# A hybrid decoder layer on eight cores: memory's keys and values moved into pass 1, the sample's state products moved beside its last two heads, and x loaded at its end

## The chip, the cores and the metric

The kernel runs on all 8 cores of one Trainium2 chip. Each core takes half a prompt (1024 of 2048 tokens, after a first pass over the other half where it needs its state) and 16 of the 128 sample tokens. The metric is the device time in microseconds of the slowest core.

## What is computed

One layer of a decoder: a mixer of two parallel groups (a gated linear recurrence, RG-LRU, and an mLSTM with a matrix state), cross-attention into 256 memory tokens, and an MLP with squared ReLU, each with a norm in front and an addition to x behind. Cut to what the change touches:

```python
def mem_kv(mem, w):
    mn = rmsnorm(mem, w['g_mem'])
    mk = (mn @ w['w_mk']).reshape(B, N_MEM, X_HEADS, X_HD)
    mv = (mn @ w['w_mv']).reshape(B, N_MEM, X_HEADS, X_HD)
    return mk, mv                      # outputs, and the operands of the cross-attention

# mixer of the 16 sample tokens (one step, T = 1), per token and head:
num = w_inter * (C @ q) + s * v        # C: 256x256 old state
h   = num / max(|den|, exp(-m_t))
C_new = g_state * C + g_in * outer(v, k)
y = concatenate([y_rnn, y_ml]) @ w_out
x = x + y                              # x is added first here
```

## The kernel before, in words

Everything is written by hand: five programs (TensorE, ScalarE, VectorE, GpSimd, SyncE), each a list in its own order, tied by counting semaphores. Activations lie with the features on the 128 partitions and the tokens along the free axis. Every weight is cut into blocks of 2048x256 (1 MB in bf16, read as 2 MB of float32) that GpSimd's queue loads in the order of the list `HL` (`plan_h`) into four slots `hs`; load i waits until TensorE is through with block i-4.

The stages, by the time of the profile:
- 0 to 345 us, pass 0: the other half of the prompt, for its final states alone.
- 345 to 832, pass 1: the core's own tokens, in two halves (`pr`) of two mLSTM heads each. Each half has blocks v, v, o, o (each 128 matmuls of 256 columns), u, u, the convolution, and then two heads. `head_beside` puts the eight 128-token chunks of a head among the twelve tiles of two projection blocks (x beside the even head, ge beside the odd one). A chunk i gives TensorE `chunk_states` (S, dC) ahead of the projection tile and `chunk_values` (num, inter) behind it. VectorE's `states` makes Pb and C32 from them and the next chunk's gv, then `of_x`/`of_ge` takes the projection, then `outputs` makes ndv. `head_end` of a head comes in the next head, or behind the last one.
- 832 to 1138, a mixed stage. VectorE and ScalarE work off the last four of the eight channel groups of the recurrence: `taps` and `cast` (VectorE), two gate products (TensorE), `lru_all` (ScalarE: two tanh, two exponentials, a root, with table loads), `lru` (two products, the scan, the product with gel), `lru_out` (ScalarE), `lru_squares` (VectorE); group cg+1's `lru_r` waits for group cg's `lru_squares`. The sample's small operations lie between. Besides: memory's norm (memT, mn, msum, mrep, mcol), its 8 key and 8 value blocks on TensorE, their evictions into ost with stores, and copies into mkT and mvt for the attention. And `old_state`: for each of 16 tokens, 8 products of Ct (1 MB, the old state) with qR, the token's query replicated to all partitions (512 KB by DMA), reduced into CqT. Ct and qR have two slots each, and SyncE's queue asks for token n once token n-2 is done, between stores of memory's keys and values. Last, x is loaded into X (four loads of 2 MB), whose buffer lies over Ct, memT, ost and others, and so after them.
- 1138 to 1250, the output projection (`out`, 8 blocks, 768 matmuls), then the cross-attention to 1654 and the MLP to the end, which also reads the old states again and stores the new ones.

SyncE's queue is one list in order: a wait in it holds everything behind it.

Of the kernel before, what the change touches and what calls it, by code (L numbers as in the profile page):

```python
# [85 lines left out]
def build_program(known, found):  # L86
# [54 lines left out]
    with ExitStack() as es:  # L141
# [9 lines left out]
        in_mem = tally("in_mem")  # L151
# [7 lines left out]
        out_misc, out_bm, out_sl, out_n = tally("out_misc"), tally("out_bm"), tally("out_sl"), tally("out_n")  # L159
        out_state, out_pC = tally("out_state"), tally("out_pC")  # L160
# [6 lines left out]
        END = 229312  # L167
# [36 lines left out]
        zf = pm.put("zf", [NS], F32, parts=4)  # L204
        R0 = pm.at
# [74 lines left out]
        p = Plan(nc, R12, off_A)  # L280
        Ct = [p.put("Ct", [8, 256], F32) for _ in range(2)]
        qR = [p.put("qR", [1024], F32) for _ in range(2)]
        jk, jk2 = p.put("jk", [256], F32), p.put("jk2", [256], F32)
        nS, hN, pS, CqT = [p.put(n, [8, NS], F32) for n in ("nS", "hN", "pS", "CqT")]
        smR = p.put("smR", [4, NS], F32)
        gS = [p.put("gS", [4, NS], F32) for _ in range(10)]
        p = Plan(nc, R12 + 8192, R12 + 16384)
# [3 lines left out]

        p = Plan(nc, off_A, off_B)
        memT = p.put("memT", [16, 256], F32)
        mn = p.put("mn", [16, 256], BF16)
        ost = [p.put("ost", [2, 256], F32) for _ in range(4)]
        p = Plan(nc, off_RM, off_RM + 4096)
        mrep, mcol = p.put("mrep", [256], F32), p.put("mcol", [2], F32)
# [41 lines left out]
        for pr in range(2):  # L339
            plan_in(0, "x", 0, pr * 2, pr * 2 + 1)  # L340
            plan_in(0, "v", 12, pr * 2, pr * 2 + 1)
            plan_in(0, "u", 8, pr * 2, pr * 2 + 1)
        plan_h((1, "g"), w_g_d)
        for pr in range(2):
            plan_in(1, "v", 12, pr * 2, pr * 2 + 1)
            plan_in(1, "o", 16, pr * 2, pr * 2 + 1)
            plan_in(1, "u", 8, pr * 2, pr * 2 + 1)
            plan_in(1, "x", 0, pr * 2, pr * 2 + 1)
            plan_in(1, "ge", 4, pr * 2, pr * 2 + 1)
        for j in range(8):  # L350
            plan_h(("mk", j), w_mk_d[j])
        for j in range(8):
            plan_h(("mv", j), w_mv_d[j])
# [46 lines left out]
        def tensor_program(e):  # L400
# [160 lines left out]

            def values(nm, blk, gates=None, last=None):
# [57 lines left out]
            def head_beside(h, nm, of, last=None):  # L620
# [4 lines left out]
                for blk in (h // 2 * 2, h // 2 * 2 + 1):  # L625
# [15 lines left out]
                    PE.note("h", hi)  # L641

            for pr in range(2):
                if pr == 0:
                    values("v", 0)
                    values("v", 1)
                    values("o", 0)
                    values("o", 1)
                else:
                    values("v", 2, gates=0, last=1)  # L650
                    values("v", 3, gates=1)
                    values("o", 2)
                    values("o", 3)
                for blk in (pr * 2, pr * 2 + 1):
# [8 lines left out]
                    PE.note("h", hi)  # L663
                convolution(1, pr)
# [50 lines left out]

            def mem_keys(jb):
                slot, hi = h_in(("mk", jb))
                b = take(acc, ("mk", jb), DVE, "mk", jb)
                for j in range(2):
                    for c in range(16):  # L720
                        t = e.matmul(PS[:, b, j * 256:(j + 1) * 256], slot[:, c, j * 128:(j + 1) * 128], mn[:, c, :], start=c == 0, stop=c == 15)
                t.then_inc(PE.sem, PE.up("mk", jb))
                PE.note("h", hi)

            def mem_values(jb):
                slot, hi = h_in(("mv", jb))
                b = take(acc, ("mv", jb), ACT, "mv", jb)
                for i in range(2):
                    for c in range(16):
                        t = e.matmul(PS[:, b, i * 256:(i + 1) * 256], mn[:, c, i * 128:(i + 1) * 128], slot[:, c, :], start=c == 0, stop=c == 15)  # L730
                t.then_inc(PE.sem, PE.up("mv", jb))
                PE.note("h", hi)
            e.wait_ge(DVE.sem, DVE.at("mn"))
            for jb in range(3):
                mem_keys(jb)
            e.wait_ge(ACT.sem, ACT.at("msq"))
            b = take(aux, "msum", ACT, "mrep")
            for c in range(16):
                t = e.matmul(PS[:, b, 0:256], onesf[:, :], memT[:, c, :], start=c == 0, stop=c == 15)
            t.then_inc(PE.sem, PE.up("msum"))  # L740
            lru_gates(1, 5)
            mem_keys(3)

            e.wait_ge(DVE.sem, DVE.at("mrep"))
            b = take(aux, "mcol", DVE, "mcol")
            for i in range(2):
                t = e.matmul(PS[:, b, i:i + 1], mrep[:, i * 128:(i + 1) * 128], idf[:, 0:1], start=True, stop=True)
            t.then_inc(PE.sem, PE.up("mcol"))
            mem_keys(4)
            mem_keys(5)  # L750

# [4 lines left out]
            mem_keys(6)  # L756
            mem_keys(7)
            lru_gates(1, 7)
            for jb in range(8):
                mem_values(jb)  # L760
# [207 lines left out]
        def scalar_program(e):  # L968
# [337 lines left out]
            for jb in range(3):  # L1306
                key_copy(jb)
# [1201 lines left out]
```

## Time and profile before

| | us |
|---|---|
| median of 3 runs | 2684.87 |
| lowest, highest | 2606.71, 2880.71 |
| the profiled execution | 2624.28 |
| its span, slowest core (core 6) | 2622.7 |
| spans of the eight cores | 2591.3 to 2622.7 |

| engine | busy us | share of the span |
|---|---|---|
| TensorE (PE) | 2137.7 | 82% |
| VectorE (DVE) | 1046.9 | 40% |
| ScalarE (ACT) | 730.4 | 28% |
| GpSimd (POOL) | 136.9 | 5% |

A share over the whole span mixes stages with different limits, so the stages are read one by one: in which of them TensorE stands, and for what. "PEclk" or "granted clock" is the mean clock that TensorE was given, as a share of full speed. A product "jk<-Ct,qR" is named by its outputs and inputs; L1875 is a line of the kernel.

### The profile page before, as it was taken

How to read it: one execution, taken by the hardware profiler on the slowest of the kernel's cores; microseconds unless marked ns; L12 is line 12 of the kernel's file. 1: busy time of each engine (PE TensorE's matmuls, PEld its weight loads, DVE VectorE, ACT ScalarE, POOL GpSimd, SP SyncE). 2: the span in 40 equal slices, each digit the busy share in tenths (PEclk: the TensorE clock that was granted, in tenths of full speed). 3: DMA queues.
4: the chain of work that ended last, by engine and by line, in shares of the span. 5: the costliest groups of instructions: out<-in, count | busy, mean ns of one | idle time of the engine just before them, and what ended most of it. 6: DMA issues, size and time to landing. Idle time of an engine off the chain costs nothing.

```text
span 2622.7 us, 37871 instructions; the slowest of 8 cores (2591.3 to 2622.7 us)
## 1 busy us (share of the span) xinstructions
PE 2137.7 (82%) x14146; PEld 1388.1 (53%) x14146; DVE 1046.9 (40%) x2062; ACT 730.4 (28%) x1224; POOL 136.9 (5%) x242
## 2 busy tenths in 40 slices
PE   2678889879886623079998589999999999999992
PEld 0344567557444522046665246666666666666661
DVE  2574751454345743447432123432232223223335
ACT  2363842445534531013111123330031023003210
POOL 2001020100000000000000000000000000000000
PEclk9799999977897866589998789999999999999996
DMA  9452524112213889754488994475467447536516
GB/s 171 103 99 59 107 39 80 33 33 49 52 33 76 156 198 197 192 144 77 80 141 148 169 183 84 81 176 116 79 145 162 81 98 168 121 69 157 113 33 130
DMA packets 110748, 290.71 MB, mean 111 GB/s; under 512 B 18394, under 2 KB 79066, under 8 KB 88282
## 3 DMA queue, kind: packets, MB, share of 16 engines
q0 software_dynamic: 32480, 178.27, 39.5%
q1 hardware_dynamic: 78090, 110.02, 14.8%
q8 instruction: 118, 1.93, 0.3%
q14 instruction: 60, 0.49, 0.1%
HBM read 435.29 MB, written 31.23 MB: 178 GB/s over the span
## 4 chain that ended last, share of the span: by engine, by line
PE 68%; DMA 12%; DVE 9%; ACT 5%; issue 4%; SPq 2%; DVEq 0%; ACTq 0%; POOLq 0%
PE ps L949 17%; PE ps L963 17%; PE ps L432 9%; PE ps L440 5%; PE ps L802 5%; PE ps L935 4%; PE ps L783 4%; DMA qR<-qk_rows 3%; DMA hs<-cv 1%; DMA xss<-xT 1%; DVE jk L1875 1%; DVE X L2203 1%; PE ps L475 1%; DMA xst<-xT 1%; DMA hs<-w_cq 1%
## 5 line engine op out<-in xcount | busy, mean ns | idle before, releaser
L949 PE MATMUL ps<-hq,hs 128*128 128x347 bf16 (+1 forms) x3072 | 456.6, 313 | 3.9 <-DVE tmp L2176 3.9
L963 PE MATMUL ps<-hG,hs 128*128 128x347 bf16 (+1 forms) x3072 | 453.8, 311 | 0.0
L949 PEld LDWEIGHTS ps<-hq,hs 128*128 128x128 bf16 x3072 | 301.4, 98 | 158.7 <-issue 4.5
L963 PEld LDWEIGHTS ps<-hG,hs 128*128 128x128 bf16 x3072 | 300.5, 98 | 152.6
L432 PE MATMUL ps<-xg,hs 128*128 128x347 bf16 (+2 forms) x1616 | 300.6, 348 | 13.3 <-DVE rtail L1489 13.3
L1414 ACT ACTIVATE hG<-tmp 128x347 bf16<-128x347 f32 (+1 forms) x192 | 94.5, 493 | 647.8 <-DVE tmp L2176 647.8
L432 PEld LDWEIGHTS ps<-xg,hs 128*128 128x128 bf16 x1616 | 164.5, 102 | 134.2 <-issue 16.7
L440 PE MATMUL ps<-hs,xg 128*128 128x256 bf16 x1536 | 189.4, 290 | 6.0 <-ACT ogt L1066 3.3
L2176 DVE SCALAR_TENSOR_TENSOR tmp<-ps,nsum 128x347 f32<-128x347 f32 (+1 forms) x192 | 99.2, 517 | 232.1 <-PE ps L949 231.4
L2189 DVE TENSOR_TENSOR X<-X,ps 128x347 f32<-128x347 f32 x144 | 74.3, 516 | 259.3 <-PE ps L963 259.3
L440 PEld LDWEIGHTS ps<-hs,xg 128*128 128x128 bf16 x1536 | 158.7, 104 | 35.6 <-issue 8.0
L802 PE MATMUL ps<-hq,hs 128*128 128x347 bf16 (+1 forms) x768 | 121.5, 323 | 14.5 <-DMA hs<-w_cq 10.7
L783 PE MATMUL ps<-yT,hs 128*128 128x347 bf16 (+1 forms) x768 | 117.7, 318 | 15.0 <-DVE tmp L2039 13.0
L935 PE MATMUL ps<-qc,hs 128*128 128x347 bf16 (+1 forms) x768 | 115.4, 315 | 2.8 <-DMA hs<-w_co 2.8
L802 PEld LDWEIGHTS ps<-hq,hs 128*128 128x128 bf16 x768 | 77.2, 101 | 58.6 <-issue 16.7
L783 PEld LDWEIGHTS ps<-yT,hs 128*128 128x128 bf16 x768 | 76.4, 100 | 56.2 <-issue 15.6
L935 PEld LDWEIGHTS ps<-qc,hs 128*128 128x128 bf16 x768 | 75.7, 99 | 42.2 <-issue 2.9
L1875 DVE SCALAR_TENSOR_TENSOR jk<-Ct,qR 128x256 f32<-128x256 f32 x128 | 54.4, 425 | 100.7 <-DMA qR<-qk_rows 88.4
L1337 ACT ACTIVATE hq<-X,prm 128x1040 bf16<-128x1040 f32 x32 | 37.2, 1162 | 186.2 <-DVE X L2045 100.8
L2184 DVE SCALAR_TENSOR_TENSOR Cu<-Cu,wi_s,tC 128x256 f32<-128x256 f32 x128 | 56.7, 483 | 71.3 <-ACT tC L1423 71.0
L730 PE MATMUL ps<-hs,mn 128*128 128x256 bf16 x256 | 37.2, 319 | 51.8 <-ACT ost L1271 46.7
L1333 ACT ACTIVATE sqf<-X 128x1040 f32<-128x1040 f32 x48 | 51.3, 1069 | 97.1 <-DVE nsum L2023 84.5
(373 smaller groups left out, 2164.2 us busy)
## 6 DMA issues: line engine op xcount, KB each, us to landing
hs<-w_in POOLq DMA_DIRECT2D x32, 1024.0 KB, 9.2
hs<-w_up POOLq DMA_DIRECT2D x32, 1024.0 KB, 8.1
hs<-w_down POOLq DMA_DIRECT2D x32, 1024.0 KB, 9.5
Ct<-s_C SPq DMA_DIRECT2D x16, 1024.0 KB, 13.3
hs<-ck POOLq DMA_DIRECT2D x16, 1024.0 KB, 10.9
hs<-cv POOLq DMA_DIRECT2D x16, 1024.0 KB, 20.0
Cu<-s_C SPq DMA_DIRECT2D x16, 1024.0 KB, 7.1
o_sC<-Cu SPq DMA_DIRECT2D x16, 1024.0 KB, 10.4
```

The costliest lines, as they stand in the source:

```text
L432: t = e.matmul(PS[:, b, 0:n], slot[:, c, j * 128:(j + 1) * 128], xg(q)[:, c, t0:t0 + n], start=c == 0, stop=c == 15)
L440: t = e.matmul(PS[:, b, i2 * 256:(i2 + 1) * 256], xg(q)[:, c, t0:t0 + 128], slot[:, c, :], start=c == 0, stop=c == 15)
L783: t = e.matmul(PS[:, b, 0:n], slot[:, c, j * 128:(j + 1) * 128], yT[:, c, t0:t0 + n], start=c % 8 == 0, stop=c % 8 == 7)
L802: t = e.matmul(PS[:, b, 0:n], slot[:, c, j * 128:(j + 1) * 128], hq[:, c, t0:t0 + n], start=c == 0, stop=c == 15)
L935: t = e.matmul(PS[:, b, 0:n], slot[:, c, j * 128:(j + 1) * 128], qc[:, c, t0:t0 + n], start=c == 0, stop=c == 15)
L949: t = e.matmul(PS[:, b, 0:n], slot[:, c, j * 128:(j + 1) * 128], hq[:, c, t0:t0 + n], start=c == 0, stop=c == 15)
L963: t = e.matmul(PS[:, b, 0:n], slot[:, c, j * 128:(j + 1) * 128], hG[:, c, t0:t0 + n], start=c == 0, stop=c == 15)
L1414: e.activation(hG[:, m, t0:t0 + n], tmp[k % 3][:, 0:n], AF.Square).then_inc(ACT.sem, ACT.up("hG", g, m, ti))
L1875: t = e.scalar_tensor_tensor(jk2[:, :], Ct[s2][:, hv, :], 1.0, qR[s2][:, h * 256:(h + 1) * 256], op0=ALU.mult, op1=ALU.mult, accum_out=CqT ...
L2176: e.scalar_tensor_tensor(tmp[k % 3][:, 0:n], PS[:, pacc.bank(("up", g, m, ti)), 0:n], 0.0, nsum[:, t0:t0 + n], op0=ALU.max, op1=ALU.mult). ...
L2184: e.scalar_tensor_tensor(Cu[s2][:, hv, :], Cu[s2][:, hv, :], wi_s[:, hv // 2, tok:tok + 1], tC[u][:, :], op0=ALU.mult, op1=ALU.add).then_i ...
L2189: e.tensor_tensor(X[:, m, t0:t0 + n], X[:, m, t0:t0 + n], PS[:, pacc.bank(("dn", g, m, ti)), 0:n], ALU.add).then_inc(DVE.sem, DVE.up("dn", ...
```

## The change

Nothing that is computed changes. By parts:

1. Memory's blocks go from behind pass 1 among the blocks of its first half: two key blocks after each of v0, v1, o0 (and o1), two value blocks after u0 and u1, one after each of the four x and ge blocks of heads 0 and 1. memT is loaded right after pass 0 in two halves into the place of pass 0's input; its squares and norm come with v0. The bf16 copies into mkT and mvt go: their place still holds wqb, wkb and C32. Instead GpSimd's queue reads both back from the outputs in HBM once the mixer is done (behind the load of output block 3), and the first scores wait for that.
2. The products with the old states go beside heads 2 and 3: 32 half tokens (two heads of a token each: Ct 512 KB, qR 256 KB, again two slots), one after each chunk's outputs and two after each third tile. The wait of each product for the one before goes, as it now writes in place.
3. Buffers of the sample's tail go into the place of wqb, wkb and C32, so srcS, h0S, nS and smR are loaded after the last product and after C32's store. That frees X's place: x is loaded from the end of pass 1 on.
4. The order of the tail on VectorE and ScalarE is new: lru(1,4) before cast(1,5), the sample's output (hN, hsq, yS) between groups 6 and 7.

```diff
+        beside = {("v", 0): (("mk", 0), ("mk", 1)), ("v", 1): (("mk", 2), ("mk", 3)), ("o", 0): (("mk", 4), ("mk", 5)), ("o", 1): (("mk", 6), ("mk", 7)),
+                  ("u", 0): (("mv", 0), ("mv", 1)), ("u", 1): (("mv", 2), ("mv", 3)), ("x", 0): (("mv", 4),), ("x", 1): (("mv", 5),), ("ge", 0): (("mv", 6),), ("ge", 1): (("mv", 7),)}
@@ TensorE
+            def mem_blocks(nm, blk):
+                for kv, jb in beside[(nm, blk)]:
...
+                    slot, hi = h_in((kv, jb))
+                    b = take(acc, (kv, jb), DVE if kv == "mk" else ACT, kv, jb)
...
                 if pr == 0:
                     values("v", 0)
+                    mem_norm()
+                    mem_blocks("v", 0)
+                    mem_columns()
                     values("v", 1)
+                    mem_blocks("v", 1)
...
             def prompt_scores(h):
                 e.wait_ge(DVE.sem, DVE.at("cq", h * 4 + 3, 2))
+                if h == 0:
+                    e.wait_ge(in_kv.sem, in_kv.at())
@@ VectorE
+            def old_state(n):
+                tok, hp = divmod(n, 2)
+                e.wait_ge(in_C[n % 2].sem, in_C[n % 2].at(n))
+                e.wait_ge(in_R[n % 2].sem, in_R[n % 2].at("q", n))
...
+                for q4 in range(4):
+                    C_q = Ct[n % 2][:, q4, :]
+                    e.scalar_tensor_tensor(C_q, C_q, 1.0, qR[n % 2][:, q4 // 2 * 256:q4 // 2 * 256 + 256], op0=ALU.mult, op1=ALU.mult, accum_out=CqT[:, hp * 4 + q4, tok:tok + 1]).then_inc(DVE.sem, DVE.up())
...
                             if k % 3 < 2 and k > 0:
                                 outputs(h, k // 3 * 2 + k % 3)
+                            if h > 1:
+                                for n in ((k // 3 * 4 + k % 3,) if k % 3 < 2 else (k // 3 * 4 + 2, k // 3 * 4 + 3)):
+                                    old_state((h - 2) * 16 + n)
@@ GpSimd
+                if i == HI[("out", 3)]:
+                    for t in out_mem:
+                        e.wait_ge(t.sem, t.at("end"))
+                    e.wait_ge(DVE.sem, DVE.at("yS"))
...
+                    e.dma_start(out=mkT[:, :, :], in_=omk_d).then_inc(in_kv.sem, in_kv.up(by=16))
+                    e.dma_start(out=mvt[:, :, :], in_=omv_d.rearrange("(i p) n -> p i n", p=128)).then_inc(in_kv.sem, in_kv.up(by=16))
@@ SyncE
             e.wait_ge(PE.sem, PE.at("pass 0"))
+            for half in range(2):
+                e.dma_start(out=memT[half][:, :, :], in_=mem_d[:, half * 8:half * 8 + 8, :]).then_inc(in_mem[half].sem, in_mem[half].up(by=16))
...
+            for n in range(2 * NS):
+                tok, hp = divmod(n, 2)
+                if n > 1:
+                    e.wait_ge(DVE.sem, DVE.at("Cq", n - 2))
+                e.dma_start(out=qR[n % 2][:, :], in_=qk_d[tok, 0, hp * 512:hp * 512 + 512].partition_broadcast(128)).then_inc(in_R[n % 2].sem, in_R[n % 2].up("q", n, by=16))
+                e.dma_start(out=Ct[n % 2][:, :, :], in_=sC_d[tok, hp * 2:hp * 2 + 2].rearrange("h (vh p) k -> p (h vh) k", p=128)).then_inc(in_C[n % 2].sem, in_C[n % 2].up(n, by=16))
+            e.wait_ge(DVE.sem, DVE.at("C32", 1, 3, 7))
+            e.wait_ge(ACT.sem, ACT.at("Cb", 3, 7))
+            e.dma_start(out=opC_d, in_=C32[:, :, :, :]).then_inc(out_pC.sem, out_pC.up(by=16))
...
             e.wait_ge(PE.sem, PE.at("pass 1"))
+            e.wait_ge(DVE.sem, DVE.at("Cq", 2 * NS - 1))
             for dst, srcd in ((srcS[:, :, :, :], src_d), (h0S[:, :, :], sh_d)):
...
+            load_X(0)
+            load_X(1)
             e.wait_ge(DVE.sem, DVE.at("ytk", 3, 1))
+            load_X(2)
+            e.wait_ge(DVE.sem, DVE.at("xcb", 1, 4))
+            load_X(3)
```

## Rows read from the trace of the kernel before

**Rows 1.** The cores, spans and mean granted clocks.
```profile
core 6: 2622.7 us, clock 0.899
```

**Rows 2.** Stage, us, then PE, PEld, DVE, ACT, POOL busy, clock, DMA share, GB/s.
```profile
370.00:455.00 85.00, 85.00 (x771) 66.17 (x769) 18.33 (x37) 21.37 (x41) 15.90 (x22) 0.99 0.39 72
455.00:590.00 135.00, 111.62 (x720) 71.81 (x720) 67.08 (x177) 57.39 (x127) 11.46 (x20) 0.85 0.18 34
723.00:830.00 107.00, 89.63 (x564) 56.22 (x561) 55.27 (x153) 42.27 (x92) 2.12 (x4) 0.89 0.17 31
842.00:1138.00 296.00, 98.66 (x646) 73.61 (x646) 137.25 (x367) 75.51 (x111) 8.46 (x16) 0.66 0.84 197
1400.00:1500.00 100.00, 68.81 (x400) 38.48 (x398) 21.40 (x52) 16.06 (x49) 8.90 (x17) 0.83 0.95 158
```

**Rows 3.** The chain in order of time: start us, us, what.
```profile
914.91 23.45 DMA qR<-qk_rows
...
1059.97 12.72 DMA o_mv<-ost
1086.27 9.19 DMA qR<-qk_rows
1100.32 7.10 DMA qR<-qk_rows
1116.89 20.50 DMA X<-xT
1138.36 108.94 PE ps L783 x720
```

**Rows 4.** The waits, 832 to 1138: who for whom, us, times, longest.
```profile
DVE jk L1875 <- DMA qR<-qk_rows: 88.4, 10, 26.9
```

**Rows 5.** Groups of instructions, 842 to 1138: xcount | busy us, mean ns | idle before.
```profile
L1532 DVE SCALAR_TENSOR_TENSOR xc<-xrb,prm,xc 128x1024 f32<-128x1024 bf16 x12 | 15.4, 1285 | 1.3
L1548 DVE TENSOR_TENSOR_SCAN ii<-rr,hcar,mu 128x1024 f32<-128x1024 f32 x4 | 9.4, 2350 | 0.4
L1991 DVE RECIPROCAL ssum<-ssum 128x347 f32<-128x347 f32 (+1 forms) x3 | 6.7, 2284 | 11.3 <-ACT ssum L1323 11.3
L1024 ACT ACT_TABLE_LOAD x4 | 5.1, 1283 | 14.0 <-DVE ssum L1560 9.6 <-PE ps L456 4.4
L1033 ACT ACTIVATE mu<-rr,cols 128x1024 f32<-128x1024 f32 x4 | 5.0, 1250 | 0.0
```

**Rows 6.** Pieces in order of time: start us, us, what.
```profile
375.17 13.99 PE ps L440 x128
...
841.98 0.81 DVE L1529 TENSOR_SCALAR xc<-xrb,prm 128x1024 f32<-128x1024 bf16 x1
...
873.69 7.14 PE L739 MATMUL ps<-memT,onesf 128*128 128x256 f32 x32 [0.63 <-ACT gS L1284]
...
962.03 1.15 ACT L1043 ACTIVATE yT<-ii,prm 128x1024 bf16<-128x1024 f32 x1 [35.18 <-DVE ii L1553]
...
990.70 1.15 ACT L1043 ACTIVATE yT<-ii,prm 128x1024 bf16<-128x1024 f32 x1 [12.16 <-DVE ii L1553]
...
1116.63 8.75 PE L783 MATMUL ps<-yT,hs 128*128 128x347 bf16 x48 [2.05 <-DVE yT L2013]
```

**Rows 7.** A product with Ct in time order; DMA issues: KB, median us to landing.
```profile
909.89 0.43 DVE L1875 SCALAR_TENSOR_TENSOR jk<-Ct,qR 128x256 f32<-128x256 f32 x1
910.25 0.08 DVE L1875 DVE_READ_ACCUMULATOR jk<-Ct,qR 128x1 f32 x1
910.43 0.43 DVE L1875 SCALAR_TENSOR_TENSOR jk<-Ct,qR 128x256 f32<-128x256 f32 x1
...
qR<-qk_rows SPq DMA_DIRECT2D x16, 512.0 KB, 15.7
...
o_smc<-uS SPq DMA_DIRECT2D x1, 64.0 KB, 2.7
```

**Rows 8.** A group of instructions on DVE, 723 to 830 (heads 2 and 3).
```profile
L1708 DVE TENSOR_TENSOR Eh<-Eh,m 128x512 bf16<-128x512 bf16 x4 | 2.8, 692 | 38.6 <-ACT Eh L1141 38.6
```

More of the change, by code:

```diff
@@ L150, in build_program @@
         in_xs, in_bm, in_ns, in_ss = tally("in_xs"), tally("in_bm"), tally("in_ns"), tally("in_ss")
-        in_mem = tally("in_mem")
+        in_mem = [tally("in_mem%d" % i) for i in range(2)]
+        in_kv = tally("in_kv")
         in_C = [tally("in_C%d" % i) for i in range(2)]
@@ L204, in build_program @@
         zf = pm.put("zf", [NS], F32, parts=4)
+        mcol = pm.put("mcol", [2], F32)
         R0 = pm.at
@@ L290, in build_program @@
         xcbS = p.put("xcbS", [8, NS], BF16)
[L292 to L297, printed above, removed]
+        jk = p.put("jk", [256], F32)
+        hN, pS = [p.put(n, [8, NS], F32) for n in ("hN", "pS")]
+        p = Plan(nc, off_mv, off_lw)
+        nS = p.put("nS", [8, NS], F32)
+        smR = p.put("smR", [4, NS], F32)
+        gS = [p.put("gS", [4, NS], F32) for _ in range(10)]
         p = Plan(nc, R12, END)
@@ L714, in tensor_program @@
             t.then_inc(PE.sem, PE.up("riS"))
[L716 to L740, printed above, removed]
-            lru_gates(1, 5)
[L742 to L750, printed above, removed]
+            lru_gates(1, 5)
             e.wait_ge(DVE.sem, DVE.at("qkn"))
@@ L755, in tensor_program @@
             lru_gates(1, 6)
-            mem_keys(6)
-            mem_keys(7)
             lru_gates(1, 7)
-            for jb in range(8):
-                mem_values(jb)
-            PE.note("mem end")
+            e.wait_ge(DVE.sem, DVE.at("hsq"))
+            b = take(aux, "hsq", DVE, "hms")
+            e.matmul(PS[:, b, 0:128], onesf[:, :], pS[:, :, :].rearrange("p c t -> p (c t)"), start=True, stop=True).then_inc(PE.sem, PE.up("hsq"))
             e.wait_ge(DVE.sem, DVE.at("lru", 1, 7))
@@ L1204, in scalar_program @@
                     gate_rows(1)
-                    for ip in range(4):
-                        values(1, 0, ip)
+                    values(1, 0, 0)
+                    mem_squares(0)
+                    values(1, 0, 1)
+                    mem_squares(1)
+                    values(1, 0, 2)
+                    values(1, 0, 3)
+                    mem_root()
                     gate_exps(1)
@@ L1212, in scalar_program @@
                             out_gate(blk, ip)
+                    for jb in range(4):
+                        mem_values(jb)
                 else:
```

313 lines of the change are left out of this document (140 added, 173 removed).

## Prediction

> **What bounds the kernel now.** I read the cores first: the slowest, core 6, has a span of 2622.7 us [rows 1]; the profiled execution took 2624.3 us, 1.6 us more than its span. Then the stages [rows 2]. From 1138 to the end TensorE (PE) is busy or waits for weights, and the change leaves that part alone. Before it, in the first half of pass 1 (370 to 455), PE has no gap: 85.0 of 85 us. Between the end of pass 1's heads and the first matmul of the output projection (842 to 1138) PE is busy for only 98.7 of 296 us. This stage is the subject. The chain of waits [rows 3] shows what it hangs on: the landing of the replicated rows q (qR) that each token's product with its old state needs, stores of memory's values, then the load of x, which waits for buffers that lie under all of this. The waits say it in a sum [rows 4]: VectorE (DVE) stood 88.4 us for qR, in ten waits. So it is a latency stage: two slots, one transfer behind the other, in a stretch where the DMA share is 0.84.
>
> **What leaves that stage, and what stays.** Three things leave: the 16 blocks of memory's keys and values, the 128 products with Ct, and the wait for x. Left is one chain through DVE and ScalarE (ACT): the last four groups of the recurrence with the sample's small operations between them. I rebuild it from the durations of [rows 5], starting at 842.0 where taps(4) start [rows 6]. Durations of DVE's other operations on 1024 columns are near those shown (1.2 us a product, 0.7 a cast), those of the sample's small ones 0.3, a pitch of 0.4 where one waits for the other.
> - Group 4: four taps and the cast, 0.8+3x1.3+0.7, with gaps 5.8 us. The sample's convolution (nine small operations, 3.4) and the two copies of zS (0.7) free the bank that the gates' second half needs; before, that waited behind mn. ACT then has a tanh pair, two exponentials, a table and a root: 1.3+2.5+1.3+1.1, with the gate matmul 7.2. DVE's two products, the scan and the gate product after it: 1.2+2.4+0.2+1.2, with gaps 5.3. Sum 22.
> - Group 5: the order written down puts cast, riS, jk and taps(6) ahead of its start, and ACT has rS, aS, mS with two table loads: 11.4. ACT's round (table, r, i, two exponentials, table, root) is 8.6, DVE's 5.3. Sum 25.
> - Group 6: cast, nS, the sums of qk and taps(7) stand ahead of lru_squares(5): 11.4, then 8.6 and 5.3. Sum 25.
> - Group 7: cast, the hN products and squares, 4.7, then 8.6 and 5.3. Sum 19.
> - The end: lru_out 2.1, squares 1.3, PE's sums and ACT's roots 2.5, three reciprocals 3x2.28 = 6.8. Sum 13.
>
> Together 104 us in place of 296.4 (842.0 to 1138.4). But before 1138.4 PE had already run the first 48 of the 768 output matmuls and then stood for x [rows 6]; the other 720 took 108.9 us [rows 3], so these 48 are 7 us that come back. **185 saved**. Bounds: nothing but the rounds themselves (2.1+1.3+8.6+5.3 = 17.3 each) gives 22+3x17.3+13 = 87; the slowest undisturbed round seen, from ACT's lru_out at 962.03 to the next at 990.70 [rows 6], gives 22+3x28.7+13 = 121. So 168 to 202.
>
> What could be late there: srcS and h0S are now asked for after the last product, nS and smR after C32's 1 MB store has landed. The heads' end still holds head_end(3) and taps(4), some 15 us, so they are there by 851. x (four loads, 8.3 MB) starts at the end of the last head, and not at 1108. The last landed 20.5 us after its issue in the old place [rows 3]; four of these one after the other are 82 us, inside 104, so I put x at nothing; with the cover gone it would cost up to 20. in_kv (4 MB read, 2 MB written) stands in POOL's queue behind out block 3 and ahead of out block 4, and waits for yS. Block 4's slot is free only after block 0's 14 us, and the first use of mkT is some 150 us later. Nothing as well.
>
> **Memory's blocks in pass 1.** PE has no gap there, so they cost their full time. A block is 32 matmuls of 256 columns. The chain has 128 such in 13.99 us [rows 6], so 3.5 each at a granted clock of 0.99: 16 make 56. The sum of squares (L739, 32 pieces in float32) moves too, 7.1 [rows 6], and mcol 0.5. Four of the blocks lie beside heads 0 and 1, where the granted clock is 0.85 [rows 2]: 3 more. **67 added**; bounds 62 (heads' gaps swallow some) and 85 (clock at 0.8 all through, 56/0.8+8+7 of small waits). ACT and DVE are busy 21 and 18 of 85 us there, so evictions (0.7 us a key block, 0.9 a value block) hide, as do mn and the two squares (4.4 and 3.6 in one piece before). On SP's queue memT goes ahead of bufM, and the sixteen 256 KB stores ahead of uS's store; rowqk comes at 715 and finds them done. POOL's diagonals start one block earlier.
>
> Do the weights keep up? A round is now one block of 14.2 and two of 3.5: 7.1 us a load. At 1400 to 1500, with a DMA share of 0.95, POOL issued 17 such loads, 5.9 us each [rows 2]. And three other blocks, 21 us, always lie between the release of a slot and its use. It fits, at 83% of what that stretch shows.
>
> **The products beside heads 2 and 3.** Each is 425 ns and an accumulator read of 83, and with the wait between them 538 apart (909.89 to 910.43) [rows 7]. As the change drops that wait I take 0.44: a half token of four is 1.75 us, 32 make 56 (69 at the old spacing). Is there room? In 723 to 830 DVE is busy 55.3 of 107 [rows 2], so it looks half empty, though 38.6 of its idle time are waits for the first Eh of a half head [rows 8]. DVE holds PE's next work: Pb, gv and C32 of chunk i+1 stand behind the products of chunk i, and PE can't write num before Pb. With 2.5 (states, with the two C32 of 0.48 each, and outputs) + 0.5 (of_x) + 1.75 a chunk's step goes to 4.75 us, past PE's 3.0, and the step without a chunk, with two halves, to 4.0. DVE becomes the bound: 55+56 = 111.
>
> Then the transfers. 32 halves go through two slots, and where two halves stand together the second is asked for only after the half before them, (0.5+1.75) ahead of its use. Ct and qR of a whole token, 1.5 MB, landed 7.1 and 9.2 us after the issue in the stretch with least traffic [rows 3]. A half lies between 3.6 (all in proportion) and 7.1 (no gain by size); I take 5.0, with 0.9 of issue. Wait 3.6, eight times, of which the last of each head hides behind the next head's queries and behind head_squares(3): 6x3.6 = 21. Of the old idle time the starts stay (first Eh of each head, head_end(2)): about 20. So 111+21+20 = 152, plus 5 for a lower clock of PE, against 107: **50 added**, bounds 20 (no waits, 0.44 spacing, idle filled) and 95 (0.54 spacing +13, a landing of 8 us +24, clock +8).
>
> The Trainium skill (DMA: Bandwidth & Descriptors, Anatomy of one DMA) gives a fixed cost of some 2 us a transfer besides one in proportion to the bytes, which speaks against halving the transfers. The trace agrees that there is such a floor: uS's store of 64 KB took 2.7 us [rows 7]. By the page's fit a half pair would land in 3.8 us, an estimate; the eight waits would be 2.4 each and the sum 7 us less.
>
> **The sum.** 2622.7 - 185 + 67 + 50 = 2554.7 of span; with 1.6 around it **2556 us**. The median of the three runs shown is 2684.9, their lowest 2606.7: the profiled execution is 0.7% above the lowest and 2.3% below the median, so I count from the profile.
>
> **The rivals.**
> A. *The ring sets the pace of heads 2 and 3.* If a half lands as slowly as a token did over the whole old stage, 15.7 us for qR [rows 7], two slots give 16x(15.7+1.75) = 279 us against 107: +172, and 2622.7-185+67+172+1.6 = **2678**, slower than before. It is worse than before from a landing of 12.3 us on (118 us added). For it: s_C, qR's replication and the w_in loads run on all cores at once. Against it: the share in this stage is 0.17 now, while the 15.7 comes from one of 0.84. Chance 0.06.
> B. *The heads swallow more than I think*: landing 8 to 10 us, or both PE and DVE in each other's way. 16x(9+1.75) = 172, plus 20 of starts: +85, so **2591**. For it: w_in's 1 MB loads fall in between. Against it: the 7.1 of [rows 3]. Chance 0.17.
> C. *Weights or the clock set pass 1's first half.* If a load takes 8.5 us with memT and the stores beside it, 18 loads lose 1.4 each, 25 us; the same price has a clock of 0.8 with waits: **2581**. For it: 72 GB/s at share 0.39 becomes twice that. Chance 0.09.
> D. *The products fill idle time.* DVE's idle 51.7 of 107 us takes nearly all of them, heads +15: **2521**. Against it: the order in DVE's queue. Chance 0.08.
> E. The forecast, within its bounds. Chance 0.60.
>
> **How the numbers follow.** 2% of 2624 is 52, so under 2572 is faster; about 2% is what a measurement of this kernel can tell from no change. E lies from 2525 to 2590: 0.50 of its 0.60 below 2572, the rest above. With D's 0.08 and 0.02 each of B and C that is faster 0.62. Slower (over 2676) is A, 0.06. Within 2%: 0.32. The range runs from D's side, 2512, over C and B to 2615; it leaves out A and the ends of D and B. The likeliest case's own range is 2525 to 2590.
>
> **What the next profile would show.** Right: from taps(4) to the first output matmul 95 to 120 us with no DMA in the chain; PE gapless in the first half with three blocks per 21 us; DVE in heads 2 and 3 over 0.7 busy, its largest wait a DMA of Ct or qR of 2 to 5 us, eight times. Wrong: heads 2 and 3 over 200 us together, or PE waiting for hs in the first half, or X or in_kv as releaser of the output or the first scores. I would be wrong most cheaply on the landing of a half.

## The result, and the profile after

The changed kernel takes 2564.2 us in the median of its runs (2560.5 to 2787.6), the profiled execution 2562.0; the ratio to the kernel before is 0.9835, with an interval of 0.9806 to 0.9864. So it is faster, by 1.6%, which is inside the 2% of "no change". The forecast, 2556, is 6 us off the profiled execution, but it was counted down from one of 2624.3, and the gain of 68 us that it stood for was in truth one of 43 to 45. Whole times need care: in the execution of 2787.6 the cores of one die had a clock of 0.83, and in some of the kernels below several cores reach queries(2) some 10 to 20 us later than the others, at a lower clock in places that no edit touches (most of it in pass 0, 0.80 in place of 0.93), so I compare stage by stage.

The cores first, of the changed kernel (slowest: core 1) and then core 1 of the kernel before, which is not its slowest:

```profile
core 1: 2560.5 us, clock 0.916
```

```profile
core 1: 2605.5 us, clock 0.904
```

"queries(2)" below is the first matmul of head 2's queries, and a stage's border. From the windows of the kernel before, core 1's and core 6's way to it (stage, us, PE, PEld, DVE, ACT, POOL busy, clock, DMA share, GB/s):

```profile
540.00:700.00 160.00, 133.48 (x1074) 97.58 (x1073) 84.49 (x143) 82.33 (x132) 4.55 (x8) 0.91 0.29 54
...
540.00:714.00 174.00, 156.41 (x1113) 108.34 (x1112) 84.03 (x142) 83.31 (x134) 4.42 (x8) 0.78 0.27 50
```

Core 6, from which the prediction counted, had a granted clock of 0.78 in this stretch and core 1 one of 0.91; core 6 came to queries(2) 12 us later. Like for like, core 1 went from 2605.5 to 2560.5: 45 us less. That is the base to judge the terms by.

The changed kernel's stages, from the windows (columns as above):

```profile
372.00:494.00 122.00, 122.00 (x1107) 102.83 (x1105) 21.32 (x44) 20.39 (x39) 9.04 (x17) 1.00 0.93 156
777.00:960.00 183.00, 103.47 (x568) 61.58 (x566) 97.25 (x399) 45.05 (x104) 2.11 (x4) 0.75 0.65 165
971.00:1073.00 102.00, 14.30 (x50) 5.93 (x47) 69.74 (x99) 54.19 (x68) 1.24 (x2) 0.50 0.25 80
```

The first answers to pass 1's first half in [rows 2]: still no gap on PE, and the DMA share has gone from 0.39 to 0.93. The second is heads 2 and 3: PE busy for 103 of 183 us where it was 89.6 of 107. The third is what is left of the old 296 us. The borders of the stages, in order of time (start us, us, what):

```profile
342.19 1.99 PE L427 MATMUL ps<-nrep,onesf 128*128 128x347 f32 x6 [1.24 <-DVE C L1639]
...
769.51 2.08 PE L619 MATMUL ps<-uc,wqb 128*128 128x512 bf16 x8
...
970.63 0.81 DVE L1533 TENSOR_SCALAR xc<-xrb,prm 128x1024 f32<-128x1024 bf16 x1
...
1073.58 6.59 PE L790 MATMUL ps<-yT,hs 128*128 128x347 bf16 x32 [5.39 <-DVE ssum L2011]
```

And the same borders on core 1 before, in order of time, then a piece of its chain:

```profile
702.76 1.47 PE L581 MATMUL ps<-uc,wqb 128*128 128x512 bf16 x6
...
829.78 0.81 DVE L1529 TENSOR_SCALAR xc<-xrb,prm 128x1024 f32<-128x1024 bf16 x1
...
1129.68 108.84 PE ps L783 x720
```

| core 1, stage | before | after | difference | forecast |
|---|---|---|---|---|
| start to queries(2) | 702.8 | 769.5 | +66.7 | +67 |
| queries(2) to taps(4) | 127.0 | 201.1 | +74.1 | +50 |
| taps(4) to the output's matmuls (less the 7 us of the 48 that ran early) | 292.9 | 103.0 | -189.9 | -185 |
| the output's matmuls and all behind | 1482.8 | 1486.9 | +4.1 | 0 |
| sum | 2605.5 | 2560.5 | -45.0 | -68 |

Of 23 us that are missing, 24 are in one line, heads 2 and 3; the last two lines miss their forecasts by 5 and 4 in opposite directions. The other cores say the same: core by core heads 2 and 3 grew by 68 to 76 us, and the way to queries(2) by 59 to 67 on the six cores whose clock was not lowered in the profile of the kernel before.

What ended the waits in heads 2 and 3 is in the waits of DVE, and in one of PE's, from 770 to 971 (who for whom, us, times, longest):

```profile
DVE Ct L1772 <- DMA Ct<-s_C: 62.4, 13, 11.1
DVE Eh L1712 <- ACT Eh L1153: 20.5, 1, 20.5
...
PE ps L642 <- DVE gv L1705: 48.9, 6, 13.9
```

PE stood for what DVE has to make behind the products (gv), and for no weights. The prediction had six waits of DVE for Ct of 3.6 us, 21 us. There are thirteen, 62.4 us. The DMA issues (KB, median us to landing) and, in order of time, POOL's issues, then DVE's wait before the second of the two halves that stand together, eight in all:

```profile
Ct<-s_C SPq DMA_DIRECT2D x32, 512.0 KB, 6.0
...
qR<-qk_rows SPq DMA_DIRECT2D x32, 256.0 KB, 4.9
```

```profile
808.71 0.53 POOL L2211 DMA_DIRECT2D hs<-w_out  x1 [61.11 <-PE ps L438]
851.80 0.53 POOL L2211 DMA_DIRECT2D hs<-w_out  x1 [42.57 <-PE ps L619]
907.33 0.53 POOL L2211 DMA_DIRECT2D hs<-w_out  x1 [55.00 <-PE ps L438]
947.38 0.53 POOL L2211 DMA_DIRECT2D hs<-w_out  x1 [39.52 <-PE ps L438]
```

```profile
798.71 0.43 DVE L1772 SCALAR_TENSOR_TENSOR Ct<-Ct,qR 128x256 f32<-128x256 f32 x1 [5.64 <-DMA Ct<-s_C]
...
823.06 0.42 DVE L1772 SCALAR_TENSOR_TENSOR Ct<-Ct,qR 128x256 f32<-128x256 f32 x1 [11.09 <-DMA Ct<-s_C]
840.58 0.43 DVE L1772 SCALAR_TENSOR_TENSOR Ct<-Ct,qR 128x256 f32<-128x256 f32 x1 [3.96 <-DMA Ct<-s_C]
...
864.93 0.43 DVE L1772 SCALAR_TENSOR_TENSOR Ct<-Ct,qR 128x256 f32<-128x256 f32 x1 [10.93 <-DMA Ct<-s_C]
...
896.99 0.43 DVE L1772 SCALAR_TENSOR_TENSOR Ct<-Ct,qR 128x256 f32<-128x256 f32 x1 [4.17 <-DMA Ct<-s_C]
...
918.93 0.42 DVE L1772 SCALAR_TENSOR_TENSOR Ct<-Ct,qR 128x256 f32<-128x256 f32 x1 [8.53 <-DMA Ct<-s_C]
...
936.16 0.42 DVE L1772 SCALAR_TENSOR_TENSOR Ct<-Ct,qR 128x256 f32<-128x256 f32 x1 [2.85 <-DMA Ct<-s_C]
...
960.16 0.42 DVE L1772 SCALAR_TENSOR_TENSOR Ct<-Ct,qR 128x256 f32<-128x256 f32 x1 [9.87 <-DMA Ct<-s_C]
```

These eight sum to 57.0 us; the other five waits, before the first half of a pair, sum to 5.3. The eight are of two kinds: four of 2.9 to 5.6 us (16.6 together), and four of 8.5 to 11.1 (40.4), each behind the issue of a 1 MB load of the output's weights (808.71, 851.80, 907.33 and 947.38). The chain holds three of these four, with 14.01, 11.23 and 12.42 us of Ct's landing; the one before 864.93 lies together with head 3's queries and is not in it. That gave the theories.

### The profile page after: what moved, and what is told of

It is laid out like the page before. It is cut to its first block, busy times and chain, and to the rows that moved or that the text cites. A ratio compares the mean times of both kernels' runs of the same rounds, so it can differ in the third digit from the quotient of the medians.

```text
span 2560.5 us, 37801 instructions; the slowest of 8 cores (2545.3 to 2560.5 us)
## 1 busy us (share of the span) xinstructions
PE 2119.1 (83%) x14146; PEld 1378.6 (54%) x14146; DVE 1035.7 (40%) x2063; ACT 722.9 (28%) x1202; POOL 142.9 (6%) x244
## 4 chain that ended last, share of the span: by engine, by line
PE 71%; DVE 10%; DMA 8%; ACT 5%; issue 4%; SPq 0%; DVEq 0%; ACTq 0%; POOLq 0%
PE ps L958 18%; PE ps L972 18%; PE ps L438 8%; PE ps L790 4%; PE ps L944 4%; PE ps L809 4%; PE ps L446 4%; DMA Ct<-s_C 2%; DMA hs<-cv 2%; DMA xss<-xT 1%; DVE xc L1536 1%; DVE ii L1552 1%; PE ps L594 1%; PE ps L596 1%; DVE X L2202 1%
## 5 line engine op out<-in xcount | busy, mean ns | idle before, releaser
L446 PE MATMUL ps<-hs,xg 128*128 128x256 bf16 x1536 | 178.8, 280 | 9.5 <-ACT ogt L1078 6.3
L446 PEld LDWEIGHTS ps<-hs,xg 128*128 128x128 bf16 x1536 | 153.5, 100 | 33.9 <-issue 11.2
L809 PE MATMUL ps<-hq,hs 128*128 128x347 bf16 (+1 forms) x768 | 119.5, 319 | 14.7 <-DMA hs<-w_cq 10.1
L462 PE MATMUL ps<-xcb,lwab 128*128 128x512 bf16 x32 | 11.6, 450 | 80.7 <-DVE xcb L1542 27.0
L1772 DVE SCALAR_TENSOR_TENSOR Ct<-Ct,qR 128x256 f32<-128x256 f32 x128 | 46.6, 421 | 62.4 <-DMA Ct<-s_C 62.4
## 6 DMA issues: line engine op xcount, KB each, us to landing
o_sC<-Cu SPq DMA_DIRECT2D x16, 1024.0 KB, 10.1
```

The costliest lines, as they stand in the source:

```text
L446: t = e.matmul(PS[:, b, i2 * 256:(i2 + 1) * 256], xg(q)[:, c, t0:t0 + 128], slot[:, c, :], start=c == 0, stop=c == 15)
L809: t = e.matmul(PS[:, b, 0:n], slot[:, c, j * 128:(j + 1) * 128], hq[:, c, t0:t0 + n], start=c == 0, stop=c == 15)
```

## The experiments

The two slots of Ct and qR are called the ring: a half is asked for when the half two before it is done. **Theory 1**: DVE's work is sized right or too high, and what was missed are waits for transfers; **1a** because of the weight loads beside them, **1b** because two slots are too few for the landing. **Theory 2**: DVE and PE, which wait for each other across the products, lose the time, and the waits only fill it.

**No loads.** All but the first two loads of Ct and of qR are left out, so the output differs. The products stay; a wait for the product two before replaces the wait for the transfer.

```diff
+                if n < 2:
                     e.wait_ge(in_C[n % 2].sem, in_C[n % 2].at(n))
                     e.wait_ge(in_R[n % 2].sem, in_R[n % 2].at("q", n))
+                else:
+                    e.wait_ge(DVE.sem, DVE.at("Cq", n - 2))
...
                 if n > 1:
-                    e.wait_ge(DVE.sem, DVE.at("Cq", n - 2))
+                    break
```

> Only the first two halves of Ct and qR are loaded; the other 30 loads of each are left out and the products read what lies in the slots, so the output differs. DVE's products stay. In the changed kernel the stretch from queries(2) to taps(4) took 201 us and DVE waited 62 us in it for Ct. Theory 1 (the waits for the transfers are what the forecast missed, the work of the products on DVE is sized right): the stretch falls by 45 to 62 us, to 139 to 156, and the time to 2500 to 2517. Theory 2 (DVE's and PE's exchange over the products behind which Pb and num stand is the cost; the waits only fill time that would be lost anyway): it falls by less than 20, time over 2542.

Measured: 2502.9 us in its one run. Queries(2) to taps(4) took 139.8 us on the slowest core, in place of 201.1. The window of the stretch, and its largest wait of DVE:

```profile
770.00:910.00 140.00, 97.23 (x609) 58.55 (x608) 103.85 (x424) 54.05 (x122) 2.12 (x4) 0.90 0.27 61
```

```profile
DVE Eh L1712 <- ACT Eh L1153: 31.0, 3, 20.5
```

Theory 2 falls: with the waits gone 61 us are gone from the stretch too, 59 from the whole time. That this is nearly the sum of the thirteen waits, 62.4, is in part chance: where the changed kernel has its 10.93 before 864.93, this one has a wait of 9.59 for Eh, so that one cost little, and the others cost more than their own length. The run takes away the traffic along with the waits, and the clock in the stretch rose; but PE had waited there for DVE and for no weights, so the landing is what stood in the way.

The run also prices the products: the stretch is only 12.8 us longer than without any (127.0), though they keep DVE busy for 44.5 us (1.39 a half, below). The rest went into DVE's idle time.

**Output weights held, and a third slot, each alone.** In the first, POOL's queue waits before the output's first block until the last product has run; in the second, half n goes to slot n % 3 in place of n % 2, the third lying in space that is free then (two more waits in SyncE's queue see to that).

```diff
                 if i >= NH:
                     e.wait_ge(PE.sem, PE.at("h", i - NH))
+                if i == HI[("out", 0)]:
+                    e.wait_ge(DVE.sem, DVE.at("Cq", 2 * NS - 1))
```

```diff
-        Ct = [p.put("Ct", [4, 256], F32) for _ in range(2)]
+        Ct = [p.put("Ct", [4, 256], F32) for _ in range(2)] + [Plan(nc, R0 + 2080 * 14, R0 + 2080 * 16).put("Ct", [4, 256], F32)]
...
-                if n > 1:
-                    e.wait_ge(DVE.sem, DVE.at("Cq", n - 2))
...
+                if n == 2:
+                    e.wait_ge(out_bm.sem, out_bm.at())
+                if n > 2:
+                    e.wait_ge(DVE.sem, DVE.at("Cq", n - 3))
+                if n == NS + 1:
+                    e.wait_ge(PE.sem, PE.at("kt", 1, 3, 3))
```

> The four 1 MB loads of the output projection's first weights are held until the last product has run; in the changed kernel the longest waits for Ct (9.9 to 14.0 us) coincide with the four. They are then late in no stage: the first of them is needed some 100 us later. Theory 1a (these loads beside the halves make the long waits): the four long waits fall to the others' 4 to 6 us, 4 x 6 = 24 us less, time 2532 to 2545. Theory 1b (two slots and the landing of a half, whatever runs beside it): within 5 us of 2562.

> A third slot for Ct and qR, so that a half is asked for one half earlier; nothing else changes. A slot's round with two is product 1.4 + issue 0.9 + landing 6.0 = 8.3 us for two halves, 4.2 a half, 133 us for 32; with three 2.8 a half. Theory 1b (slots and landing): waits for Ct fall from 62 to under 25 us, time 2520 to 2535. Theory 1a (the weight loads alone): three slots shorten each of the four long waits by the 2 to 5 us of earlier asking only, time 2540 to 2555. Theory 2: under 10 us.

Measured: held 2545.7 us (ratio to the kernel before 0.9765, 0.9730 to 0.9800), third slot 2536.3 (0.9720, 0.9689 to 0.9750). DVE's waits in the first:

```profile
DVE Ct L1772 <- DMA Ct<-s_C: 39.7, 13, 6.4
```

its waits where the four long ones were (halves 7, 15, 23 and 31),

```profile
816.13 0.42 DVE L1772 SCALAR_TENSOR_TENSOR Ct<-Ct,qR 128x256 f32<-128x256 f32 x1 [3.18 <-DMA Ct<-s_C]
...
851.18 0.43 DVE L1772 SCALAR_TENSOR_TENSOR Ct<-Ct,qR 128x256 f32<-128x256 f32 x1 [4.54 <-DMA Ct<-s_C]
...
899.97 0.43 DVE L1772 SCALAR_TENSOR_TENSOR Ct<-Ct,qR 128x256 f32<-128x256 f32 x1 [2.92 <-DMA Ct<-s_C]
...
933.90 0.42 DVE L1772 SCALAR_TENSOR_TENSOR Ct<-Ct,qR 128x256 f32<-128x256 f32 x1 [2.96 <-DMA Ct<-s_C]
```

and waits and DMA issues in the second:

```profile
DVE Ct L1776 <- DMA Ct<-s_C: 33.0, 14, 6.6
...
Ct<-s_C SPq DMA_DIRECT2D x32, 512.0 KB, 8.6
```

The stretch is 176.4 us with the loads held and 170.4 with the third slot. Theories 1a and 1b both hold in part. Holding takes away the long waits (the longest falls from 11.1 to 6.4 us, the sum by 22.7) and leaves thirteen short ones; the eight before the second half of a pair are now 2.9 to 6.4 us, 4.0 in the mean. The third slot takes 29 off the sum, though the landing has risen from 6.0 to 8.6: more transfers at a time, each slower, so not the 37 and more that I expected of it. Both times came out 1 us above the ranges given for the theories, 2532 to 2545 and 2520 to 2535.

**One half a tile.** The order is the only thing that changes.

```diff
-                                for n in ((k // 3 * 4 + k % 3,) if k % 3 < 2 else (k // 3 * 4 + 2, k // 3 * 4 + 3)):
+                                for n in ((k,) if k < 11 else (11, 12, 13, 14, 15)):
```

> One half behind each of the first 11 tiles of a head and the last five behind the twelfth, in place of one, one, two. If the pairs of halves side by side make the short waits, the eight pairs lose them (8 x 4 = 32 us) and the five at a head's end cost four waits of 4 to 6 us each, of which head 2's lie behind head 3's queries: time 2540 to 2555. If the ring of two slots as a whole sets the pace (4.2 us a half), the order matters little: within 8 us of 2562. Worse than 2570 if the head's end is where nothing covers them.

Measured: 2560.2 us (ratio 0.9811, 0.9780 to 0.9841); the stretch 196.6.

```profile
DVE Ct L1772 <- DMA Ct<-s_C: 63.7, 22, 7.6
```

The same 63 us, now in 22 pieces. The pairs are the place of the waits in the changed kernel, but not their cause: taken apart, they hand most of the loss on to other halves. Something is won by it, all the same: in the mean of the eight cores the stretch is 192.6 us in place of 197.7.

**Both remedies, and both with the spread order.** No new edit.

> The third slot and the held output weights together. Alone they took 17 us (held loads) and 26 us (third slot) from the 2562. If they remove different waits (a long one beside each weight load, short ones where two halves stand side by side), they add: 2562 - 43 = 2519, and DVE waits for Ct under 20 us. If both only give the same waits more air, the sum is that of the better one: 2530 to 2536.

> As the kernel with the third slot and the held weights, and one half behind each of a head's first 11 tiles, five behind the twelfth. With three slots the single halves are spaced wider than a slot needs; the five at the end cost two or three waits of some 5 us. If the pairs still cost waits, 5 to 12 us less than the kernel with slots and held loads; if not, 0 to 10 us more.

Measured: 2529.1 us (0.9677, 0.9633 to 0.9721) and 2535.0 (0.9678, 0.9638 to 0.9719), with lowest times of 2521.7 and 2522.4. The stretch is 158.8 and 156.4, the waits of the two:

```profile
DVE Ct L1776 <- DMA Ct<-s_C: 21.5, 13, 4.6
```

```profile
DVE Ct L1776 <- DMA Ct<-s_C: 25.5, 14, 3.2
```

From 201.1, holding alone is 24.7 and the slot alone 30.7; together 42.3 and not 55.4: they share some of the waits, so the outcome lies between the two that were written down. The order adds nothing that the times can tell; in the mean of the eight cores it takes the stretch from 156.7 to 153.2. In both the end of the recurrence took longer, 107.0 and 105.9 us in place of 103.0; the last experiment follows that up.

**No q rows.** The replicated rows are loaded for the first two halves only, and all products read those.

```diff
+                if n < 2:
                     e.wait_ge(in_R[n % 2].sem, in_R[n % 2].at("q", n))
...
+                if n < 2:
                     e.dma_start(out=qR[n % 2][:, :], in_=qk_d[tok, 0, hp * 512:hp * 512 + 512].partition_broadcast(128)).then_inc(in_R[n % 2].sem, in_R[n % 2].up("q", n, by=16))
```

> Two slots as in the changed kernel; of the replicated q rows only the first two are loaded (the products read those again, so the output differs), Ct's 32 halves all are. A third of the ring's bytes and half of its transfers are gone. If the landing of Ct is set by the bytes in flight (replication included), it falls from 6.0 to 4 to 4.6 us, the waits from 62 to 30 to 45 us and the time to 2535 to 2545. If it is set by the 512 KB transfer itself, the landing stays over 5.3 and the time over 2550.

Measured: 2541.5 us in its one run, the stretch 163.8 on the slowest core.

```profile
DVE Ct L1773 <- DMA Ct<-s_C: 27.9, 10, 4.8
...
Ct<-s_C SPq DMA_DIRECT2D x32, 512.0 KB, 4.5
```

Ct's landing falls from 6.0 to 4.5 us: a quarter of it was the 256 KB of q beside it. The waits fell to 28, below the 30 that I gave. So the landing goes by what is in flight together, which agrees with the rise by the third slot and with the shorter waits when the weights are held. Whether the bytes of q or the number of transfers weigh more is not separated here: the run takes away both.

**Memory's matmuls twice.** Each block's products are formed twice into the same bank, `for j in (0, 1, 0, 1)`.

> The matmuls of the 16 blocks of memory's keys and values are done twice over into the same bank, with the loads as they are. If the blocks cost their full time on TensorE and the weight loads hide behind it, pass 1 up to queries(2) grows by 16 x 3.5 = 56 us, 52 to 62, and the time to 2614 to 2624. If the loads had a part in the 66 us that the blocks added there (weights, not TensorE, as the bound), the second set fills time that is now a wait, and it grows by less than 45.

Measured: 2619.4 us in its one run, +57.4 against the profiled 2562.0 (core 3: queries(2) at 826.0 in place of 769.5 of the changed kernel's slowest). In the chain a pair of blocks has its double length, and nothing comes between:

```profile
380.40 13.97 PE ps L594 x128
394.71 13.99 PE ps L446 x128
409.50 13.99 PE ps L594 x128
```

So TensorE alone set the price of memory's blocks, 3.5 us each, 56 of the 66 us, and their loads had no part in that. Most of the rest is the sum of squares of the norm, 7.0 us in the changed kernel's chain.

**x loaded late.** The first load of x waits for the recurrence's last group.

```diff
+            e.wait_ge(DVE.sem, DVE.at("lru", 1, 7))
             load_X(0)
```

> The changed kernel, but the four loads of x are issued only behind the recurrence's last group, some 14 us ahead of the output projection, in place of 110 us ahead. In the changed kernel they landed 5.6, 12.4 and 16.6 us after their issue with the last heads' end beside them. If x at the end of the heads only took away a wait of the old place (the step put it at nothing, up to 20 us with the cover gone), the first of the four lands about when the output's first bank wants it and the time is 2562 to 2582. If even 14 us are cover enough, within 3 us of 2562: then the early loads are worth nothing by themselves, and the stage was shortened by the other two parts.

Measured: 2584.4 us (0.9864, 0.9765 to 0.9963). Its chain:

```profile
1076.02 26.79 DMA X<-xT
...
1103.64 6.47 PE ps L790 x31
```

The output ran 48 matmuls and stood, as in the old kernel. From the first output matmul to the end its slowest core needs 1498.3 us against 1486.9: 11 us is what x's place is worth there, inside the "up to 20" of the prediction. On six others it is 6 to 13 us, on core 6 less than 1. The issues at 1074.6 to 1076.0 stand 8 to 9 us ahead of the first output matmul, not the 14 that I gave, and the last load takes 27 us to land; 9 us are no cover. The rest of the 22 is not x's: this core reached queries(2) 15 us later, and heads 2 and 3 gave 4 of them back.

**Memory's matmuls as filler in the tail.** 512 matmuls of 256 columns behind the gates' of the last four groups, first on data that is there, then on memory's weight blocks, loaded again.

```diff
+            def fill(cg):
...
+                for jb in range(4):
+                    for j in range(2):
+                        for c in range(16):
+                            e.matmul(PS[:, jb % 3, j * 256:(j + 1) * 256], lwxb[:, c % 8, :], lwab[:, c % 4 * 2:c % 4 * 2 + 2, :].rearrange("p a b -> p (a b)"), start=c == 0, stop=c == 15)
             lru_gates(1, 4)
+            fill(4)
```

> The changed kernel with 512 more matmuls of 256 columns, as many as memory's 16 blocks have, four blocks' worth behind the gate matmuls of each of the last four groups; their result is not used. TensorE is busy for 14.3 of 102 us there at a granted clock of 0.50. In pass 1's first half the 16 blocks cost 57 us. If TensorE's idle time takes them, the stretch from taps(4) to the first output matmul grows from 103 to under 118 us, time under 2577: then the blocks were moved to the dearer place. If the clock stays at 0.50, a round's four blocks take 28 us against a round of 25, and the gate matmuls of the next group stand behind them: the stretch goes to 125 to 160 us, time 2584 to 2620.

> The changed kernel with memory's 16 weight blocks loaded a second time and 512 matmuls of 256 columns run on them behind the gate matmuls of the last four groups, result not used; without the loads the same matmuls made the stretch from taps(4) to the first output matmul 106.3 us in place of 103.0, the time 2562. Four of the loads take the slots that the output's first weights held; 12 more and four of the output's follow in the stretch, 16 MB beside x's 8.3 MB, some 250 GB/s over 100 us, where pass 1's first half moved 156 and the busiest fortieth of the span 296. If the loads hide too, the stretch is under 112 us and the time under 2570: memory's blocks would cost under 10 us here against 57 in pass 1's first half. If 1 MB takes over 7 us beside x, the gates' matmuls of the next group wait behind a block: 16 x 7 = 112 to 16 x 9 = 144 us of stretch, time 2571 to 2603.

Measured: without loads the profiled execution is 2562.2 us, the changed kernel's within 0.3; taps(4) to the first output matmul took 106.0 (105.7 to 106.8 over the eight cores). With loads 2583.8 us (0.9890, 0.9848 to 0.9932), and 110 to 115 us over the eight cores (the slowest of them also reached queries(2) 17 us later, which is most of its time over 2562). The two windows:

```profile
971.00:1073.00 102.00, 70.02 (x554) 56.21 (x554) 66.94 (x97) 53.24 (x67) 1.24 (x2) 0.82 0.24 72
```

```profile
965.00:1085.00 120.00, 66.22 (x537) 52.64 (x538) 69.83 (x116) 56.80 (x74) 7.94 (x15) 0.84 1.00 208
```

The clock did not stay at 0.50: it was granted at 0.82 over the stretch, with 70 us of work on it in place of 14, and 128 fillers took 14.1 to 15.9 us, 60 in all. So the matmuls of all of memory cost 3 us here, against 57 in pass 1's first half. With the loads the DMA share is 1.00 and the stretch 7 to 12 us longer than 103, which lies across the border of the two outcomes that I had written down (under 9, and 9 to 41). An estimate from these two numbers is that memory's blocks behind the heads, as before, but with x early, would save some 57 - 12 = 45 us. It leaves out their norm, evictions and stores, and such a kernel was not built, as memory's normed input would need 8 KB a partition up to the end of the recurrence.

**Weights held a little longer.** In the kernel with slots, spread order and held weights the chain named a small load, that of m:

```profile
916.49 19.23 DMA smR<-s_m
```

Here POOL also waits for `in_ns`, which n and m raise.

> The kernel with the third slot, the spread halves and the held weights, with the weights held until the sample's n and m have landed too. In the kernels that hold the weights the stretch from taps(4) to the output took 105.5 to 107 us in place of 103.0, and in one of them the chain ran through the load of m (20 us, with 1 MB weight loads beside it). If that is what the 3 us are, the stretch is 103 to 103.5 again and the time 2 to 3 us under the kernel without it: 2515 to 2525. If x beside the weights is at fault, it stays at 105 to 107.

Measured: 2537.1 us (0.9661, 0.9565 to 0.9756), lowest 2515.0, which no other kernel that leaves nothing out reached. The stretch to the output is 103.0 on all eight cores again, queries(2) to taps(4) 150.3 to 155.4. Its cores' spans:

```profile
core 4: 2506.6 us, clock 0.922
...
core 7: 2526.7 us, clock 0.912
```

The load of m, 2.8 us in the changed kernel, took 19.2 beside 1 MB weight loads and takes 3.4 here. x beside the weights is not at fault. The time that I had given, 2515 to 2525, holds for the lowest execution and not for the median: in the profiled one six of the cores reached queries(2) 11 to 17 us later than in the changed kernel's slowest, at a clock of 0.80 in pass 0, and the two that did not, 4 and 5, have spans of 2506.6 and 2510.1. This version is faster than both kernels, by 3.4% against the one before.

## Why the prediction was wrong, point by point

- **The tail**: right. 103.0 us against the rebuilt 104, on every core; no DMA in its chain, x and in_kv waited for by nobody in it. The rebuilding from durations of single groups carried. How much of the 190 us each of the three parts brought was not run, but for x's place (11 us).
- **Memory's blocks, +67**: right. +66.7 on core 1, 59 to 67 on the cores that can be compared. That they cost their full time on PE, and the loads nothing, was shown by doubling the matmuls (+57 for 56); the weights kept up at a DMA share of 0.93. Rival C did not come.
- **Products beside heads 2 and 3, +50**: this is the step that failed; it was +74. Two of its terms missed, in opposite directions.
  - *The ring waits, "6x3.6 = 21"*: without them the stretch is 61 us shorter, and the profile has 62.4 us of them. Their place was right: 57.0 us lie before the second half of the eight pairs. What failed is the size of half of them. I had set the output weights' four 1 MB loads on POOL's queue at nothing, without a reason; in their company the wait was 10.1 us in the mean in place of 3.6, 26 us more for the four, and 25 us of the stretch went when they were held. The other four were 4.2 in the mean, near the 3.6, and with the weights held all eight were 4.0. The five short waits before a pair's first half, 5.3 us, I had not counted. Of the two that I had let hide at a head's end, head 2's did (before 864.93), head 3's (9.87) did not: the chain holds 12.42 us of Ct's landing from 947.58. Rival B spoke of w_in's loads in this place; it had the right kind of cause, and its +85 for the stage is nearer to the +74 than my +50 is.
  - *Why the rest could not be ordered away*: the ring had no slack. A round of two halves is issue and landing and product, 0.9 + 6.0 + 1.4 = 8.3 us by the median landing, so 4.2 a half or 133 us for 32; the stretch without loads, 139.8, leaves 4.4 a half. This is an argument from the durations; what shows it is that spreading the halves left the sum of the waits at 63.7, while a third slot took 29 us off it.
  - *DVE as the bound, 111 + 20 + 5 in place of 107, +29 without waits*: it was +12.8, and DVE was busy for 97 of 183 us, not the "over 0.7" that I had named as a sign of being right. A product takes 0.347 us from one to the next (below), not 0.44, and most of the products went into DVE's waits, as rival D had it (+15). I took the order in DVE's queue as reason against it; the kernel without loads says that they filled idle time all the same. So the two misses, +40 and -16, met in part inside the term itself.
- **x and in_kv at nothing**: right as placed. The late x cost 11 us on the slowest core.
- **The base**: the sum was made against core 6's execution, whose clock was 0.78 in 540 to 714. The cores view showed it as the slowest at 0.899, and core 1 beside it is 17 us shorter with the clock at 0.904; against that core the forecast sum would have been 2539, and the missed 24 us would have been visible in the time. The forecast of 2556 came near 2562 because this error, 17 us too much, and the 24 us that heads 2 and 3 took beyond their term nearly met. That is luck.
- The Trainium skill (DMA: Bandwidth & Descriptors, Anatomy of one DMA) fits a transfer that GpSimd issues by a fixed cost of some 2 us and the bytes; for Ct and qR of a half, which SyncE issues, that would be 3.8 us, an estimate. Here the shortest of the 32 landings of Ct took 4.9 us and the median 6.0; with q's rows gone the median was 4.5. The measured landing decides, and the sum by the fit would have been 7 us further off than mine.

Four products in a row in the changed kernel, for the 0.347 (798.71 to 799.75 is three steps):

```profile
799.06 0.42 DVE L1772 SCALAR_TENSOR_TENSOR Ct<-Ct,qR 128x256 f32<-128x256 f32 x1
799.41 0.08 DVE L1772 DVE_READ_ACCUMULATOR Ct<-Ct,qR 128x1 f32 x1
799.41 0.42 DVE L1772 SCALAR_TENSOR_TENSOR Ct<-Ct,qR 128x256 f32<-128x256 f32 x1
799.75 0.08 DVE L1772 DVE_READ_ACCUMULATOR Ct<-Ct,qR 128x1 f32 x1
799.75 0.42 DVE L1772 SCALAR_TENSOR_TENSOR Ct<-Ct,qR 128x256 f32<-128x256 f32 x1
```

## What to carry to other kernels

List every other queue's transfers in a stretch before pricing a ring of transfers there: loads that nobody needed for 100 us cost it 25 us here, and holding them cost 2 to 5 at the stretch behind until the small loads there were let through first. Then compare the ring's round a piece, (issue + landing + use) / slots, with the time that the consumer leaves per piece: when the two are near each other, as 4.2 and 4.4 here, a better order of the pieces gains little and a further slot much. Ask of work that is moved off a stretch which engine it used there: TensorE stood idle in the tail and took 512 matmuls for 3 us, so memory's matmuls alone were no reason to move them into a stretch where they cost 57. Whether its transfers and buffers were one was not run. And count from a core and an execution whose clock is that of the others.

## What was not expected of the hardware

- Filling TensorE's idle time changed its granted clock over the stretch from 0.50 to 0.82, so that 512 matmuls took 60 us and made the stretch 3 us longer.
- Transfers lengthen each other: Ct's 512 KB landed in a median of 4.5 us without q's rows, 6.0 with them, 8.6 with a third slot, and a load of 32 KB went from 2.8 to 19.2 us beside 1 MB weight loads.
- Products that write in place and wait for nothing start 0.347 us apart though each is shown as 0.42 busy; with the wait between them they were 0.54 apart [rows 7].
